# Two heads' attention outputs side by side, with the values held and the result left turned

### What is the reference?

```python
def native_sparse_attention(q, kv, gate_logits, ...):
    qh = (q * (dh ** -0.5)).reshape(b, s, g_, hg, dh)
    ...
    p_cmp = softmax(where(cmp_valid, s_cmp, MASK_NEG)) * cmp_valid
    o_cmp = einsum('bghsn,bngd->bsghd', p_cmp, vc)
    ...
    ps = softmax(ss)                       # selected blocks
    o_s = einsum('bqghkl,bgqkld->bqghd', ps, vg)
    ...
    pw = softmax(where(wmask, sw, MASK_NEG))     # window
    o_w = einsum('bghqs,bsgd->bqghd', pw, vwt)
    ...
    gates = sigmoid(gate_logits).reshape(b, s, g_, hg, 3)
    o = gates[..., 0:1] * o_cmp + gates[..., 1:2] * o_slc + gates[..., 2:3] * o_win
    return o.reshape(b, s, 512)
...
merged = gate[0] * (y_a @ w_br_gdn) + gate[1] * (y_b @ w_br_nsa) + gate[2] * (y_c @ w_br_sb)
```

### Which lines change?

Two heads of a key group (units 2k and 2k+1) are multiplied together. The values are the fixed operand and the turned probabilities move, so that the outputs lie one above the other as 2x64 head columns x 128 tokens, already turned. As the factor of a token now belongs to a column, it can't be a per-partition scalar: VectorE writes it on a diagonal (`wdiag`), a matmul with a block of ones spreads it over 64 partitions, and VectorE multiplies the two PSUM tiles and adds the product to `oallT`. The compressed outputs are turned early (turn 7). There is a third `pT` buffer. Some semaphores are merged.

```diff
-        pT = [at(f"pT{i}", 144.5 + 4 * i, [TB, P]) for i in range(2)]
+        pT = [at(f"pT{i}", kb_at, [TB, P]) for i, kb_at in enumerate((144.5, 148.5, 53))]
-        oall = at("oall", 184.5, [NH, ND])
+        oall, oallT = at("oall", 70.25, [NH, ND]), at("oallT", 184.5, [NH // 2, P])
+        wdiag = [at(f"wdiag{a}", kb_at, [P]) for a, kb_at in enumerate((192.5, 52.5))]
+        scaled_out, ones64 = at("scaled_out", 193, [P]), at("ones64", 52.25, [ND])
...
             if h == N0:
                 pe_cmp_out(pe)
+            if h == N0 + 1:
+                CV.wait(pe, 0, "out")
+                for k in range(NH // 2):
+                    last = nc.tensor.transpose(bank4(7)[:, k], oall[:, 2 * k:2 * k + 2].rearrange("p a n -> p (a n)"), ident[:])
+                CP.done(last)
...
+            if h == N0 + 1:
+                CP.wait(act, 0, "out_turned")
+                CA.done(nc.scalar.activation(oallT[:], bank4(7), ACT.Copy))
...
-        def pe_out(pe, u):
-            g, m, head, kind, first, n, keys, vals, mask = unit(u)
-            UN.wait(pe, u, "copied")
-
-            if u >= 1:
-                UN.wait(pe, u - 1, "sum")
+        def pe_out(pe, k):
+
+            g, first, n, vals = (unit(2 * k)[i] for i in (0, 4, 5, 7))
+            UN.wait(pe, 2 * k + 1, "copied")
+
+            if k >= 1:
+                UN.wait(pe, k - 1, "sum")
+                SB.wait(pe, min((k - 1) // 2, SU // 2 - 1), "kept")
             else:
-                CV.wait(pe, 0, "out")
-            if u >= 3:
-                SB.wait(pe, min((u - 3) // 4, SU // 2 - 1), "kept")
+                CA.wait(pe, 0, "out_copied")
+                pe.wait_ge(zeros_ok, 4)
             for j in range(n):
-                last = nc.tensor.matmul(unit_out, pT[u % 2][:, j], vals[:, first + j, ND * g:ND * g + ND],
-                                        start=(j == 0), stop=(j == n - 1))
+                for a in range(2):
+                    nc.tensor.matmul(unit_out[HB[a]], vals[:, first + j, ND * g:ND * g + ND], pT[(2 * k + a) % 3][:, j],
+                                     start=(j == 0), stop=(j == n - 1))
+            UN.wait(pe, 2 * k + 1, "weight")
+            for a in range(2):
+                last = nc.tensor.matmul(unit_weight[HB[a]], ones64[:], wdiag[a][:], start=True, stop=True)
             UN.done("out", last)
 
-        unit_out = PS[:, 7, 256:256 + ND]
+        unit_out, unit_weight = PS[:, 7, 256:256 + P], PS[:, 7, 256 + P:256 + 2 * P]
...
-            UN.wait(pe, 4 * m + 1, "sum")
+            UN.wait(pe, 2 * m, "sum")
...
-                if during(u - 3, UALL):
-                    pe_out(pe, u - 3)
+                if during(u - 3, UALL) and u % 2 == 0:
+                    pe_out(pe, (u - 4) // 2)
...
-            for bank, src, read in ((6, o_own, lambda: pe.wait_ge(gate_out, N_GATE)),
-                                    (7, oall, lambda: UN.wait(pe, UALL - 1, "sum"))):
-                read()
-                for k in range(4):
-                    last = nc.tensor.transpose(PS[:, bank, k * P:(k + 1) * P], src[:].rearrange("p h d -> p (h d)")[:, k * P:(k + 1) * P],
-                                               ident[:])
-                last.then_inc(y_turned, 1)
+            pe.wait_ge(gate_out, N_GATE)
+            for k in range(4):
+                last = nc.tensor.transpose(bank4(6)[:, k], o_own[:, k], ident[:])
+            last.then_inc(y_turned, 1)
...
-                    if u >= 2:
-                        UN.wait(act, u - 2, "out")
-                    UN.done("copied", nc.scalar.activation(pT[u % 2][:, 0:n].rearrange("p k n -> p (k n)"),
+                    if u == 2:
+                        act.wait_ge(mask_ok, 1)
+                    if u >= 3:
+                        UN.wait(act, (u - 3) // 2, "out")
+                    UN.done("copied", nc.scalar.activation(pT[u % 3][:, 0:n].rearrange("p k n -> p (k n)"),
...
+            if u >= 2:
+                UN.wait(dve, u // 2 - 1, "out")
             gate = nsa_gate[:, 3 * head + kind:3 * head + kind + 1]
-            UN.done("weight", nc.vector.tensor_tensor(wrow[:, c:c + 1], wrow[:, c:c + 1], gate, ALU.mult))
...
-            UN.done("sum", nc.vector.scalar_tensor_tensor(out=oall[:, head], in0=unit_out, scalar=wrow[:, c:c + 1],
-                                                          in1=oall[:, head], op0=ALU.mult, op1=ALU.add))
+            UN.done("weight", nc.vector.tensor_scalar(wdiag[u % 2][:], ident[:], wrow[:, c:c + 1], gate, ALU.mult, ALU.mult))
+
+        def dve_sum(dve, k):
+
+            heads = oallT[:, k % (NH // 2)]
+            UN.wait(dve, k, "out")
+            if k >= 1:
+                UN.wait(dve, k - 1, "sum")
+            dstep(nc.vector.tensor_copy(scaled_out[:], unit_weight))
+            dstep(tt(scaled_out[:], unit_out, scaled_out[:], ALU.mult))
+            CA.wait(dve, 0, "out_copied")
+            UN.done("sum", tt(heads, heads, scaled_out[:], ALU.add))
...
-                if during(h - N0 - 4, UALL):
-                    dve_sum(dve, h - N0 - 4)
+                if during(h - N0 - 3, UALL):
+                    dve_weight(dve, h - N0 - 3)
+                if during(h - N0 - 4, UALL) and (h - N0) % 2:
+                    dve_sum(dve, (h - N0 - 5) // 2)
```

More of the change, by code:

```diff
@@ L272, in build @@
         x_in = [sem(f"x_in{i}") for i in range(NX)]
-        x_ss, x_norm, x_tr, x_hi, x_lo, eps_set = (sem(n) for n in (
-            "x_ss", "x_norm", "x_tr", "x_hi", "x_lo", "eps_set"))
+        x_ss, x_norm, x_tr, x_hi, x_lo, start_set = (sem(n) for n in (
+            "x_ss", "x_norm", "x_tr", "x_hi", "x_lo", "start_set"))
+        ZEROS, EPSILON, PADS = 1, 2, 4
         def load_x(sp, i):
@@ L332, in build @@
         cw_in = at("cw_in", 192.5, [P])
-        zeros, zeros_set = at("zeros", 193.5, [P]), sem("zeros_set")
+        zeros = at("zeros", 193.5, [P])
         normg = at("normg", 193, [GD])
@@ L349, in build @@
         gc = lambda n: consts[:, GI[n]]
-        (g_small_in, cw_ok, pads_ok, conv_sum, conv_act, ab_tr, ab_tok) = (sem(n) for n in (
-            "g_small_in", "cw_ok", "pads_ok", "conv_sum", "conv_act", "ab_tr", "ab_tok"))
+        (g_small_in, cw_ok, conv_sum, conv_act, ab_tr, ab_tok) = (sem(n) for n in (
+            "g_small_in", "cw_ok", "conv_sum", "conv_act", "ab_tr", "ab_tok"))
         gs_a, gs_d, gs_p, sq_ok, ss_ok = (sem(n) for n in ("gs_a", "gs_d", "gs_p", "sq_ok", "ss_ok"))
@@ L412, in pe_proj @@
             spare = PS[:, 0, 0:P]
-            pe.wait_ge(zeros_set, 1)
+            pe.wait_ge(start_set, ZEROS)
             keep_busy(spare, 18, zeros[:])
@@ L500, in act_proj @@
             nc.scalar.preload_act_table_set("sqrt_and_others")
-            act.wait_ge(eps_set, 1)
+            act.wait_ge(start_set, EPSILON)
             for i in range(TB + 1):
@@ L514, in act_proj @@
                     if c == 0:
-                        act.wait_ge(pads_ok, 2)
+                        act.wait_ge(start_set, PADS)
                     if c >= 2:
@@ L580, in dve_proj @@
         def dve_proj(dve):
-            nc.vector.memset(zeros[:], 0.0).then_inc(zeros_set, 1)
-            nc.vector.memset(eps_t, EPS).then_inc(eps_set, 1)
+            nc.vector.memset(zeros[:], 0.0).then_inc(start_set, 1)
+            nc.vector.memset(eps_t, EPS).then_inc(start_set, 1)
             dve_norm(dve)
-            nc.vector.memset(xpad[0][:, 0:CONV - 1], 0.0).then_inc(pads_ok, 1)
-            nc.vector.memset(xpad[1][:, 0:CONV - 1], 0.0).then_inc(pads_ok, 1)
+            nc.vector.memset(xpad[0][:, 0:CONV - 1], 0.0).then_inc(start_set, 1)
+            nc.vector.memset(xpad[1][:, 0:CONV - 1], 0.0).then_inc(start_set, 1)
             dve.wait_ge(own_evac, 1)
@@ L1125, in build @@
              "vc_ok", "zeros_ok", "o_sq", "o_sum", "mask_ok", "mask_all"))
-        cmp_v_in = sem("cmp_v_in")
         wc_in = [sem("wc_in0"), sem("wc_in1")]
-        CP = Steps(sem("cmp_pe"), ["scores", "turned", "out"])
-        CA = Steps(sem("cmp_act"), ["exp", "copied"])
+        CP = Steps(sem("cmp_pe"), ["scores", "turned", "out", "out_turned"])
+        CA = Steps(sem("cmp_act"), ["exp", "copied", "out_copied"])
         CV = Steps(sem("cmp_dve"), ["shifted", "probs", "out"])
@@ L1224, in sp_attn @@
                 load_gate(sp, i)
-            sp.dma_start(cmpT[1][:], staged[S_VC]).then_inc(cmp_v_in, 16)
+            sp.dma_start(cmpT[1][:], staged[S_VC]).then_inc(n_in, 16)
             sp.dma_start(consts[:, 0:o], A["c_nsa"]).then_inc(n_in, 16)
@@ L1388, in dve_cmp @@
                     nc.vector.memset(zero, 0.0).then_inc(zeros_ok, 1)
+                nc.vector.memset(ones64[:], 1.0).then_inc(zeros_ok, 1)
                 dve.wait_ge(o_sq, 1)
@@ L1405, in dve_cmp @@
                 dve.wait_ge(kc_done, 1)
-                dve.wait_ge(cmp_v_in, 16)
+                dve.wait_ge(n_in, 32)
                 dve_window(dve, 1)
-                dve.wait_ge(n_in, 16)
                 CP.wait(dve, 0, "scores")
@@ L1613, in act_attn, with dve_weight @@
```

(19 more changed lines are left out.)

### What does the profiler show before the change?

The page is one execution under the profiler, slowest core; times in us unless marked ns, Lnnn a source line. Parts: engine busy times, 40 slices in busy tenths (PEclk is TensorE's granted clock), DMA queues, the critical chain, the costliest instruction groups (busy, mean ns, idle before and its releaser), DMA issues.

```text
span 752.0 us, 10415 instructions; the slowest of 8 cores (739.7 to 752.0 us)
## 1 busy us (share of the span) xinstructions
PE 711.2 (95%) x4315; PEld 554.9 (74%) x4315; DVE 423.1 (56%) x596; ACT 282.7 (38%) x365; POOL 126.5 (17%) x168
## 2 busy tenths in 40 slices
PE   7989999999899999999999799899999889999996
PEld 7776678887687787887878555465676778888885
DVE  4615306366995533242323466968755497877783
ACT  5422133234211112112122324564542846666661
POOL 1411212354241242222220000010400000000000
PEclk9989999999999999999999999899999998888887
DMA  8915401001223222122031994222160698799930
GB/s 248 278 60 187 149 29 32 28 29 57 66 68 78 69 60 71 52 85 76 28 141 37 312 314 151 103 85 85 41 212 0 201 351 316 209 341 352 334 134 28
DMA packets 31071, 103.32 MB, mean 137 GB/s; under 512 B 12416, under 2 KB 13104, under 8 KB 24880
## 3 DMA queue, kind: packets, MB, share of 16 engines
q1 hardware_dynamic: 30816, 102.56, 41.7%
q10 hardware_dynamic: 208, 0.09, 0.1%
HBM read 94.65 MB, written 8.00 MB: 136 GB/s over the span
## 4 chain that ended last, share of the span: by engine, by line
PE 79%; DVE 12%; DMA 4%; ACT 2%; issue 2%; SPq 0%; PEldq 0%; DVEq 0%; PEld 0%
PE PS L716 16%; PE PS L1750 15%; PE PS L255 14%; PE PS L1187 6%; PE PS L819 4%; PE PS L1470 3%; PE PS L1492 3%; PE PS L476 3%; DMA gate_raw<-in_w_own 2%; PE PS L824 1%; PE PS L1478 1%; DVE late_lo L1736 1%; PE PS L850 1%; DMA xin<-in_x 1%; DMA g_pre<-in_g_mix_pre 1%
## 5 line engine op out<-in xcount | busy, mean ns | idle before, releaser
L1736 DVE TENSOR_TENSOR late_lo<-ring,late_hi 128x2048 fp32r<-128x2048 f32 x41 | 93.6, 2291 | 20.6 <-ACT late_hi L1732 20.5
L716 PE MATMUL PS<-hT_lo,w_hi 128*128 128x512 f32 (+1 forms) x224 | 88.7, 396 | 0.0
L716 PE MATMUL PS<-hT_hi,w_hi 128*128 128x512 f32 (+1 forms) x224 | 88.5, 395 | 0.0
L716 PE MATMUL PS<-hT_hi,w_lo 128*128 128x512 f32 (+1 forms) x224 | 88.5, 395 | 0.0
L1732 ACT ACTIVATE late_hi<-ring 128x2048 fp32r<-128x2048 f32 x41 | 78.0, 1912 | 25.0 <-PE PS L1750 22.2
L236 POOL CAST w_hi<-w_raw 128x256 fp32r<-128x256 f32 (+1 forms) x74 | 35.6, 521 | 268.4 <-PE PS L716 146.4
L241 POOL TENSOR_TENSOR w_lo<-w_raw,w_hi 128x256 fp32r<-128x256 f32 (+1 forms) x74 | 78.0, 1083 | 1.9
L255 PE MATMUL PS<-hT_hi,w_hi 128*128 128x512 f32 x144 | 59.2, 411 | 4.7 <-DVE hT_lo L310 4.7
L255 PE MATMUL PS<-hT_hi,w_lo 128*128 128x512 f32 x144 | 57.8, 401 | 0.0
L255 PE MATMUL PS<-hT_lo,w_hi 128*128 128x512 f32 x144 | 57.6, 400 | 0.0
L1187 PE MATMUL PS<-gate_raw,h_own 128*128 128x512 f32 x96 | 49.8, 647 | 2.8 <-DMA gate_raw<-in_w_own 2.0
(11 more groups left out here) (321 smaller groups left out, 1375.9 us busy)
## 6 DMA issues: line engine op xcount, KB each, us to landing
ring<-in_w_own SPq DMA_DIRECT2D x42, 1024.0 KB, 8.8
gate_raw<-in_w_own SPq DMA_DIRECT2D x24, 512.0 KB, 8.6
w_raw<-in_w_ctx SPq DMA_DIRECT2D x23, 512.0 KB, 4.2
own_raw<-in_w_own SPq DMA_DIRECT2D x4, 2048.0 KB, 11.2
staged<-staging SPq DMA_DIRECT2D x12, 512.0 KB, 4.9
xin<-in_x SPq DMA_DIRECT2D x8, 512.0 KB, 8.2
svraw<-staged SPq DMA_DIRECT2D x1, 2048.0 KB, 9.8
skT<-staged SPq DMA_DIRECT2D x2, 1024.0 KB, 8.3
```

The costliest lines, as they stand in the source:

```text
L716: last = nc.tensor.matmul(PS[:, 6 + half, s.start - 512 * half:512], w[b][:, k, :], r[:, k, s], start=(n == 0), stop=(n == PER_JOB - 1))
L1736: nc.vector.tensor_tensor(late_lo[i % NSPLIT][:], ring[i % NRAW][:], late_hi[i % NSPLIT][:].bitcast(F32), ALU.subtract).then_inc(late_low, 1)
```

### How long did it take before?

| | |
|---|---|
| time, median of 3 runs | 755.29 us (754.08 to 759.12) |
| the profiled execution: time, span | 753.75 us, 752.0 us |
| spans of the cores | 739.7 to 752.0 us |
| mean granted TensorE clock of the cores | 0.946 to 0.978 |
| busy in the span: TensorE, its weight loads | 711.2 us (95%), 554.9 us (74%) |
| busy: VectorE, ScalarE, GpSimd | 423.1 us (56%), 282.7 us (38%), 126.5 us (17%) |
| the chain that ended last: TensorE, VectorE, DMA | 79%, 12%, 4% |

### What happened to the run time?

Run time stayed within half a per cent, down by 0.46%.

Over 20 runs of each kernel on the same chips the median went from 755.62 to 752.09 us; the ratio of the times is 0.9954 (95% interval 0.9932 to 0.9976), about 3.5 us off, where 7.9 us were forecast. The gain is clear of the noise, but under 1%.

A forecast was written before the change was run, and what follows sets the result against it. It took TensorE to bound the attention stage: outputs save 6.2 and 3.7 us, the spread costs 0.95, leaving 8.9; less 1 us at the start gives 7.9 us off, 747.3 us, range 743.8 to 751.5.

The forecast's parts named there:

- What bounds the stage: Attention stage: TensorE ends last, busy 64.36 of 65 us from 480 to 545 and 46.27 of 47 us from 545 to 592.
- room on VectorE for the extra work: Attention stage: at most 6.7 us more on VectorE, held by its idle time of 13.5 and 26.6 us.
- The new output form: TensorE's output matmuls: eight selected units save 6.2 us and eight window units 3.7 us.
- Spreading the factors: TensorE's added matmuls that spread the factors: 16 at 0.059 us each, costing 0.95 us.
- time taken from TensorE should come off the end, as long as VectorE keeps up: Attention stage: 8.9 us saved on TensorE, after the spread, shortens the stage if VectorE keeps up.
- The start: Stage start: TensorE waits for compressed outputs before turning them, and work from its idle time falls behind; 1 us lost, an estimate.
- the prediction's strongest way to a slower kernel: Low clock at the start some 12 us longer (6 us), VectorE's 6.7 us on the chain: about 759 us; slower by over 1%, 0.03.
- The end: Stage end: four transposes go and a chain of three VectorE operations comes, put as even.

### Why was the prediction right in its direction and wrong in its size?

**What bounds the stage: right.** The prediction took TensorE as the engine that ends last there, with room on VectorE for the extra work. Taking 4.6 us of that work off VectorE again left the stage at 114.65 us against 114.56, and the waits where they were.

**The new output form: right.** It was priced from the stick-breaking outputs, which had this form already, at 9.9 us for all 16 units. A pair of selected units now takes 1.90 us and not 2 x 1.73, a pair of window units 1.24 us and not 2 x 1.06, together 9.8 us less. The Trainium skill has this move on its page "TensorEngine Tiling (Array Packing)", in "Performance Considerations", as a swap of the stationary and the streaming operand with column tiling. This case's trace shows a gain of 1.8 times by it (3.46 to 1.90 us).

**Spreading the factors: mis-sized.** These are the matmuls with a block of ones that bring each token's factor to the partitions of its head. Their cost was put at 16 matmuls and 0.95 us. The rows count two instructions for each fp32 matmul call, as the x16 for a selected unit's 8 key blocks already showed; 16 calls are 32 instructions, 0.22 us a pair, 1.76 us in all. That is 0.8 us of the miss.

**The step that failed: "time taken from TensorE should come off the end, as long as VectorE keeps up".** This left ScalarE out, and put what the change does to the order at nothing. Multiplying two heads at once moves every second output into the neighbouring turn. In the turns without a stick-breaking output, that output used to cover ScalarE's copy of the transposes (0.7 to 1.0 us, and 0.24 us until TensorE starts), which must leave PSUM before the stick-breaking transposes may write there. In three of these four turns TensorE now waits 0.95 + 1.27 + 1.27 us. In the fourth, the earliest of the stage, ScalarE ends last anyway; there the first output had cost nothing, and now it is 1.06 us more for TensorE. This lost cover is the main cause that only 3.5 of 7.9 us came. Two kernels show it. With the old output form but the new order, nothing added, the stage behind its start went from 102.95 to 108.39 us (time 1.0129 of before, 1.0080 to 1.0177). With the changed kernel and the gate matmuls put into just those gaps, the stretch behind the start went from 99.99 to 96.13 us, and the time to 0.9916 of before (0.9898 to 0.9933), from 0.9954 (0.9932 to 0.9976). The intervals of the times just touch; the stretch was 96.12 to 96.14 us on all eight cores, against 99.96 to 100.07. That second move is no gain by itself: in the kernel before it made that stretch 3.7 us longer, since it laid open a wait of 1.4 us for VectorE's sum, with a lower clock behind it. The Trainium skill says, on the same page, under "PSUM Bottleneck", that tiling speeds up TensorE but not the copies out of PSUM. Here the copies were no longer than before, and the waits came with the new order alone, in a kernel without the new tiling (5.2 us in four waits for them, as with it); what went was the work that covered them.

**The start: not the loss of 1 us that was put on it, but no sure gain either.** The new transposes of the compressed outputs make TensorE wait 4.6 us for VectorE, where it waited 3.8 us before, and come first behind the pause. In the profiled run the start took 14.54 us, not 15.13. The transposes ran at the lower clock (0.58 from 475 to 480 us on the slowest core), and the clock was back for the gate matmuls: 1.91 us, against 3.30 before. That gain was luck. In three more profiles of kernels with the same new transposes at the start, 9 of 24 cores took 16.44 to 17.31 us, as the lower clock lasted longer; this is the prediction's strongest way to a slower kernel, in small. Over all profiles the mean start was 15.1 us with the change and 15.1 without it.

**The end: about even, as said.** From the last stick-breaking output to the late part it took 6.05 us, not 5.72. But the chain there is another: ScalarE's last copy, its load of the table for the sigmoid, and the sigmoids now end last, not TensorE's transposes of `oall`.

**The sum as it was:** behind the start, the form is worth 8.4 us (108.39 to 99.99), the order costs 5.4 us (102.95 to 108.39); the start gave 0.6 us in the profiled run. Together 3.6 us, the 3.5 of the stage. Of the order's 5.4 us, 3.5 are the gaps, 1.1 the first output, and 0.9 slower outputs and transposes around the gaps. Against the forecast of 7.9 us, the order took 5.4 us that were put at nothing and the spread 0.8 us; the start gave back 1.6 us, from a loss of 1 us to a gain of 0.6. That brought the forecast nearer than its reasoning earned.

### What carries over to other kernels?

When a change groups work that was spread out, price the new order as well as the new operations: for every step that moves, ask which engine's copy or sum it ran beside, and what covers that now. A row that says an engine is 99% busy says it has no waits at present; it is the order that hides them. A gap that opens can be filled with independent work from the same turn, but look at what that work was covering in its old place, and keep it ahead of the end of the stage.

### What did the runs show of the hardware?

- The granted clock behind a pause of TensorE is not the same on all cores of one run. Behind the pause at the start of the stage (4.6 us of waiting), one core of the changed kernel with the gaps filled by gate matmuls had a granted clock of 0.55 from 482 to 486 us and took 16.91 us for the start, while two others of the same run took 14.10 and 14.29 us.
- In the kernel before with the gate matmuls of all odd turns moved behind the outputs, TensorE paused 1.4 us for VectorE's sum, and then its clock fell: the 16 output matmuls behind the pause took 2.32 to 3.49 us on the eight cores, where before took 1.90 us for 16 in the timeline, and the granted clock on one core was 0.50 from 545 to 550 us. The changed kernel waited 1.6 us once and 1.3 us twice, and its granted clock from 485 to 580 us stayed at 1.00 on all cores. Yet the same wait of 1.6 us was followed by half clock on three cores of the kernel with the old form in pairs and on one of the kernel without the scaling, and cost each of them 1.6 to 3.4 us. With the 0.6 us wait that the kernel before has there, all eight cores agree within 0.1 us. The runs don't say what makes the difference; they do say that a lost cover can cost more than its gap.
- A wait for several semaphores that the profile puts down to ScalarE's copy was one for VectorE's sum. The program has no use for that copy at this place, and TensorE started 0.1 us behind the sum's end. It takes the program, and not the name in the profile alone, to say what a step waited for.
